# The feed-forward and gMLP stages of a two-layer encoder: one order per engine laid out at build time, 384-token tiles for the gMLP, norms from pair sums, weights in alternating blocks

**Profiler page.** One profiled execution on the slowest core, in us unless ns is written; L12 is line 12 of the kernel. 1 busy time (PEld: TensorE's weight loads), 2 busy tenths in 40 slices (PEclk: granted clock), 3 DMA queues, 4 the chain that ended last, 5 costly groups with the idle time before them and its releaser, 6 DMA issues.

```text
span 5308.8 us, 66752 instructions; the slowest of 8 cores (5271.0 to 5308.8 us)
## 1 busy us (share of the span) xinstructions
PE 3990.8 (75%) x23434; PEld 1978.4 (37%) x23606; DVE 1987.6 (37%) x2728; ACT 1899.2 (36%) x3318; POOL 1169.9 (22%) x1121
## 2 busy tenths in 40 slices
PE   6998446566777763699999995576666299999998
PEld 4454211111212221355555562232222155555555
DVE  2334255455444443222222223556456222222222
ACT  2332223345557560122222222545544322322322
POOL 1000032432232234111211112243234311111111
PEclk9999677788889886899999997788888699999999
DMA  9343801110110015721111116211114631111110
GB/s 166 115 144 92 122 8 40 39 39 3 39 40 3 33 32 68 119 60 31 36 54 31 52 28 110 54 58 48 40 40 80 115 50 46 36 47 38 36 51 22
DMA packets 269850, 301.18 MB, mean 57 GB/s; under 512 B 23116, under 2 KB 202456, under 8 KB 269528
## 3 DMA queue, kind: packets, MB, share of 16 engines
q0 software_dynamic: 135312, 86.92, 12.8%
q1 hardware_dynamic: 134216, 209.99, 12.2%
HBM read 270.15 MB, written 113.65 MB: 72 GB/s over the span
## 4 chain that ended last, share of the span: by engine, by line
PE 59%; issue 12%; DVE 11%; ACT 7%; DMA 5%; POOL 5%; SPq 0%; another core or an unknown queue 0%; DVEq 0%; POOLq 0%; ACTq 0%
PE ps L407 34%; PE ps L671 12%; ACT big L817 3%; POOL big L1426 3%; PE ps L558 2%; PE ps L540 2%; DVE big L1070 2%; PE ps L743 2%; DMA big<-x 2%; DVE big L1275 2%; POOL big L1410 1%; PE ps L560 1%; DVE big L1075 1%; DMA x<-big 1%; DVE big L1261 1%
## 5 line engine op out<-in xcount | busy, mean ns | idle before, releaser
L407 PE MATMUL ps<-big 128*128 128x384 bf16 (+4 forms) x12252 | 2250.3, 343 | 480.7 <-ACT big L960 129.0
L407 PEld LDWEIGHTS ps<-big 128*128 128x128 bf16 x12360 | 1181.5, 100 | 1513.3 <-issue 655.2
L1417 POOL TENSOR_TENSOR big<-big 128x512 f32<-128x512 f32 (+3 forms) x406 | 455.9, 1123 | 2288.4 <-DVE big L1056 2288.4
L913 ACT ACTIVATE big<-ps,big 128x512 bf16<-128x512 f32 (+3 forms) x1152 | 661.8, 667 | 515.2 <-PE ps L545 420.8
L1299 DVE TENSOR_TENSOR big<-ps,big 128x384 bf16<-128x384 f32 (+1 forms) x484 | 265.2, 551 | 1096.1 <-PE ps L407 987.3
L671 PE MATMUL ps<-big 128*128 128x384 bf16 (+1 forms) x3872 | 623.4, 324 | 0.0
L1056 DVE SCALAR_TENSOR_TENSOR big<-big,ps 128x512 f32<-128x512 f32 (+3 forms) x464 | 274.6, 601 | 802.3 <-PE ps L671 521.8
L960 ACT ACTIVATE big<-ps 128x384 f32<-128x384 f32 (+1 forms) x484 | 233.2, 486 | 814.4 <-PE ps L407 805.5
L671 PEld LDWEIGHTS ps<-big 128*128 128x128 bf16 x3872 | 378.9, 98 | 241.0
L1426 POOL TENSOR_TENSOR big<-big 128x512 f32<-128x512 f32 (+3 forms) x406 | 456.1, 1123 | 17.3 <-ACT big L806 17.3
L806 ACT ACTIVATE big<-big 128x384 f32<-128x384 f32 (+3 forms) x320 | 173.1, 548 | 763.2 <-DVE big L1056 604.3
(11 more groups left out here) (197 smaller groups left out, 2797.3 us busy)
## 6 DMA issues: line engine op xcount, KB each, us to landing
x<-big SPq DMA_DIRECT2D x24, 2048.0 KB, 8.3
big<-x SPq DMA_DIRECT2D x16, 2048.0 KB, 9.1
big<-x SPq DMA_DIRECT2D x20, 1536.0 KB, 7.5
big<-xp SPq DMA_DIRECT2D x32, 512.0 KB, 7.0
yp<-big SPq DMA_DIRECT2D x64, 256.0 KB, 2.1
big<-x POOLq DMA_DIRECT2D x20, 768.0 KB, 7.2
x<-big SPq DMA_DIRECT2D x10, 1536.0 KB, 5.9
big<-fg POOLq DMA_DIRECT2D x22, 512.0 KB, 25.4
```

The costliest lines, as they stand in the source:

```text
L407: i = mm(out, lhsT=lhs(kc), rhs=rhs(kc), start=(kc == first), stop=(kc == last))
L913: run(out=Pb[g % 4][:, e_, qlo:512], in_=bank(('s', g, e_))[:, qlo:512], func=AF.Exp, bias=biasb[t % 2][:, b, h:h + 1], scale=0.125).then_ ...
L1417: tt(out=(N.sbf if m == 7 else N.sacc)[:, 0:n], in0=(x[:, 0, 0:n] if m == 1 else N.sacc[:, 0:n]), in1=x[:, m, 0:n], op=ALU.add).then_inc(* ...
```

**Timings so far.**

| | before |
|---|---|
| time, median of 3 runs | 5494.76 us (5310.96 to 5723.27) |
| profiled execution, its own time | 5310.96 us |
| its span | 5308.8 us |
| PE busy, share of the span | 3990.8 us (75%) |
| DVE busy | 1987.6 us (37%) |
| ACT busy | 1899.2 us (36%) |
| POOL busy | 1169.9 us (22%) |
| chain that ended last | PE 59%, issue 12%, DVE 11%, ACT 7%, DMA 5%, POOL 5% |
| mean granted clock of the 8 cores | 0.871 to 0.874 |

**Computes.**

```python
D_MODEL, BATCH, SEQ, DEPTH = 1024, 8, 4096, 2
DEC_BATCH, DEC_SEQ = 8, 64
GMLP_CHUNK, GMLP_GROUPS, GMLP_DIM = 128, 8, 1024
MEM_LEN, MEM_HEADS, MEM_HEAD_DIM, MEM_DIM = 256, 4, 128, 512
D_FF = 2816
...
def layer_norm(x, g, b, out_dtype):
    xf = x.astype(jnp.float32)
    mu = jnp.mean(xf, axis=-1, keepdims=True)
    var = jnp.mean(jnp.square(xf - mu), axis=-1, keepdims=True)
    return ((xf - mu) * lax.rsqrt(var + LN_EPS) * g.astype(jnp.float32) + b.astype(jnp.float32)).astype(out_dtype)


def post_norm(x, y, g, b):
    return layer_norm(DEEPNORM_ALPHA * x.astype(jnp.float32) + y.astype(jnp.float32), g, b, x.dtype)
...
def gmlp_gate_inputs(x, w_in, b_in, g, b):
    z = jax.nn.gelu(x @ w_in + b_in, approximate=False)
    u, v = jnp.split(z, 2, axis=-1)
    return u, layer_norm(v, g, b, v.dtype)


def gmlp_spatial_prompt(v, w_s, b_s):
    bn, s_len = v.shape[:2]
    vb = v.reshape(bn, s_len // GMLP_CHUNK, GMLP_CHUNK, GMLP_GROUPS, GMLP_GROUP_DIM)
    w = w_s * jnp.tril(jnp.ones((GMLP_CHUNK, GMLP_CHUNK), w_s.dtype))
    mixed = jnp.einsum('gts,bnsgc->bntgc', w, vb) + b_s.T[None, None, :, :, None]
    return mixed.reshape(bn, s_len, GMLP_DIM)
...
def memory_attention(x, mk, mv, w_q, w_o):
    bn, t = x.shape[:2]
    q = (x @ w_q).reshape(bn, t, MEM_HEADS, MEM_HEAD_DIM)
    s = jnp.einsum('bthd,bmhd->bhtm', q, mk.astype(q.dtype), preferred_element_type=jnp.float32) * (MEM_HEAD_DIM ** -0.5)
    p = jax.nn.softmax(s, axis=-1)
    o = jnp.einsum('bhtm,bmhd->bthd', p.astype(q.dtype), mv.astype(q.dtype))
    return o.reshape(bn, t, MEM_DIM) @ w_o


def swiglu(x, w_gate, w_up, w_down):
    return (jax.nn.silu(x @ w_gate) * (x @ w_up)) @ w_down
...
def reference(...):
    for layer in range(DEPTH):
        if layer % 2 == 0:
            ...
        else:
            u, vn = gmlp_gate_inputs(yp, w_in_odd[o], b_in_odd[o], gmlp_norm_g[o], gmlp_norm_b[o])
            mix_p = (u * gmlp_spatial_prompt(vn, gmlp_w_s[o], gmlp_b_s[o])) @ w_out_odd[o]
        yp = post_norm(yp, mix_p, ln_g[layer, 0], ln_b[layer, 0])
        mk, mv = memory_kv(mem_prompt, mem_w_k[layer], mem_w_v[layer])
        yp = post_norm(yp, memory_attention(yp, mk, mv, mem_w_q[layer], mem_w_o[layer]), ln_g[layer, 1], ln_b[layer, 1])
        yp = post_norm(yp, swiglu(yp, ffn_w_gate[layer], ffn_w_up[layer], ffn_w_down[layer]), ln_g[layer, 2], ln_b[layer, 2])
```

**Modification.** The two hand-written lists are gone. `plan_rest` describes both feed-forwards and the gMLP stage as jobs, each with an engine, an estimated duration, a wished time, the jobs that it follows, and the PSUM banks that it takes and frees. `settle` plays them through once at build time and returns one list for each engine and the bank of every result; each engine walks through its own list. All 8 banks serve everything. Further:

- The gMLP stage works on the feed-forward's tiles of 384 tokens, and the 64 extra tokens share the last tile with 256 of the prompt.
- A norm: GpSimd adds neighbouring blocks in pairs (4 sums, 4 sums of squares, none depending on another), and 8 matmuls instead of 2 finish the sums. ScalarE instead of VectorE copies the mean and squares it.
- For the last norm of the gMLP stage GpSimd takes over the subtraction of the mean. After the norm before the memory attention GpSimd takes over scale and offset of the float32 copy.
- Gate and up weights lie in alternating blocks, so that the gMLP's weights, in four blocks, go where blocks of the last feed-forward tile are done with, and the second feed-forward's weights likewise.

```diff
+class PairNorm:
+
+    sq: list
+    sbf: list
+    qbf: list
+    mu: object
+    var: object
+
...
-FFN_TILES = [(i * 384, 384) for i in range(10)] + [(3840, 320)]
...
-def ffn_order(l):
-
-    out = []
-    n = len(FFN_TILES)
-    for i in range(n):
-        out.append(('ld', i))
...
-def gmlp_order():
...
+    def settle(self):
...
+                pick = None
+                if e == 'PE':
+                    starved = False
+                    for cand in sorted(ready[e]):
+                        need = len(jobs[cand[2]][4])
+                        if need == 0 or (not starved and need <= len(open_banks)):
+                            pick = cand
+                            break
+                        starved = True
+                    if pick is None:
+                        continue
...
+                elif e == 'ACT':
+                    pick = min(ready[e], key=lambda c: (c[0] + (TABLE_WORTH if jobs[c[2]][6] not in (None, table_now) else 0.0), c[1]))
+                else:
+                    pick = min(ready[e])
...
+TILES = [(i * 384, 384) for i in range(10)] + [(3840, 320)]
+NT = len(TILES)
+SMPT = NT - 1
+TABLE_WORTH = 4.0
+DMA_MB_US = 0.26
...
+def norm_jobs(o, ln, n, at, shared):
+
+    for j in range(4):
+        o.add('POOL', ('sa', ln, j), POOL_US(n), at + 1.0 * j, [('res', ln, 2 * j), ('res', ln, 2 * j + 1)] + [('st', p) for p in shared])
+        o.add('POOL', ('qa', ln, j), POOL_US(n), at + 1.0 * j + 0.5, [('sq', ln, 2 * j), ('sq', ln, 2 * j + 1)] + [('st', p) for p in shared])
+    o.add('PE', ('st', ln), PE_US(8, n), at + 4, [('qa', ln, j) for j in range(4)] + [('sa', ln, j) for j in range(4)],
+          banks=[('mean', ln), ('msq', ln)])
+    o.add('ACT', ('mu', ln), ACT_US(n), at + 4, [('st', ln)] + [('nrm', p, 1) for p in shared], frees=[('mean', ln)])
+    o.add('ACT', ('mm', ln), ACT_US(n), at + 4, [('st', ln)] + [('nrm', p, 1) for p in shared], frees=[('mean', ln)])
+    o.add('DVE', ('var', ln), DVE_US(n), at + 4, [('mm', ln)], frees=[('msq', ln)])
+    o.add('ACT', ('lnv', ln), ACT_US(n), at + 5, [('var', ln)], table='exp')
+    o.add('ACT', ('rstd', ln), ACT_US(n), at + 5, [('lnv', ln)], table='exp')
+    for h in range(2):
+        if ln[0] == 'G1':
+            o.add('POOL', ('sub', ln, h), POOL_US(4 * n), at + 5, [('mu', ln)])
+        else:
+            o.add('DVE', ('sub', ln, h), DVE_US(4 * n), at + 5, [('mu', ln)])
+        o.add('DVE', ('nrm', ln, h), DVE_US(4 * n), at + 6 + h, [('rstd', ln), ('sub', ln, h)])
+
...
+def residual_jobs(o, ln, m, n, at, after, shared):
+
+    o.add('DVE', ('res', ln, m), DVE_US(n), at, after, frees=[('proj', ln, m)])
+    o.add('ACT', ('sq', ln, m), ACT_US(n), at, [('res', ln, m)] + ([('qa', ln, m // 2 - 1)] if m >= 2 else [('qa', p, 3) for p in shared]))
...
+            t0 = at + f * 2.6
+            o.add('PE', ('g', l, i, f), PE_US(8, n), t0, [('lb', r), ('w', l, 'g', f // 2), ('u', l, i, f - 1) if f else ('u', l, i - 1, 21)], banks=[('g', l, i, f)])
+            o.add('PE', ('u', l, i, f), PE_US(8, n), t0 + 1.3, [('lb', r), ('w', l, 'u', f // 2), ('g', l, i, f)] + (prior if i == 0 else []), banks=[('u', l, i, f)])
+            o.add('ACT', ('sg', l, i, f), ACT_US(n), t0 + 1.4, [('g', l, i, f)] + ([('ht', l, i, f - 2)] if f >= 2 else [('ht', l, i - 1, 20 + f)] if i > 0 else []),
+                  frees=[('g', l, i, f)], table='silu')
+            o.add('DVE', ('ht', l, i, f), DVE_US(n), t0 + 2.7, [('sg', l, i, f), ('u', l, i, f)] + prior, frees=[('u', l, i, f)])
         for m in range(8):
+            o.add('PE', ('dn', ln, m), PE_US(22, n), at + 57.5 + 3.6 * m, [('ht', l, i, 18 if m == 0 else 21), ('u', l, i, 21), ('w', l, 'd', m // 2)], banks=[('proj', ln, m)])
+            residual_jobs(o, ln, m, n, at + 61 + 3.6 * m, [('dn', ln, m), ('ht', l, i, 21), ('lt', r)], old)
+        norm_jobs(o, ln, n, at + 62, old)
...
+    last = ('F0', SMPT)
+    fin = lambda f: [('u', 0, SMPT, f)]
+    for b in range(4):
+        o.add('POOL', ('w1', b), 1.5, base - 60 + b, fin(2 * b + 1), mb=2.1)
...
+            o.add('POOL', ('aff', ln0, c), n * 0.0016 + 0.15, at + 48 + 0.5 * c, [('xb', ln0, c)])
...
+def plan_rest():
+
+    o = Order()
+    ffn_weight_jobs(o, 0, 0, lambda j: None if j < 8 else [], lambda b: [])
+    ffn_jobs(o, 'F0', 0, 86)
+    gmlp_jobs(o, 950, 54)
+    tail = ('G1', SMPT)
+    w_free = {0: [('u1', SMPT, c) for c in range(4)], 1: [('u1', SMPT, c) for c in range(4, 8)],
+              2: [('v', SMPT, s, 0) for s in range(3)], 3: [('v', SMPT, s, 1) for s in range(3)],
+              4: [('wo', ('G0', SMPT), 7)], 5: [('wo', ('G0', SMPT), 7)], 6: [('gt', SMPT, 7), ('mix', SMPT, 7)], 7: [('wo', ('G0', SMPT), 7)],
+              8: [('wo', ('G0', SMPT), 7), ('tg', SMPT, 7)], 9: [('mo', tail, 7), ('vb', SMPT, 2, 1)], 10: [('mo', tail, 7), ('om1', SMPT, 3)]}
+    d_free = {0: [('mq', SMPT, 3)], 1: [('om1p', SMPT, 3)], 2: [('mo', tail, 7), ('nrm', tail, 1)], 3: [('nrm', tail, 1)]}
+    ffn_weight_jobs(o, 1, 1540, lambda j: w_free[j], lambda b: d_free[b])
+    ffn_jobs(o, 'F1', 1560, 86)
+    return o.settle()
+
+
+REST, PLACE, _ = plan_rest()
 
 
...
-        fg = view(0, (11, 8, 256), BF16); fu = view(45056, (11, 8, 256), BF16); fd = view(90112, (4, 22, 256), BF16)
+        gw = lambda j: view(j * 8192, (8, 256), BF16)
+        uw = lambda j: view(j * 8192 + 4096, (8, 256), BF16)
+        dw = lambda b: view(90112 + b * 11264, (22, 256), BF16)
...
-        win1 = view(0, (8, 2048), BF16)
+        w1 = [view(b * 8192, (8, 512), BF16) for b in range(4)]
...
+            def take(key, *by):
+                return claim(PLACE[key], key, *by)
+
+            for it in REST['PE']:
                 kind = it[0]
...
+                elif kind == 'st':
+                    ln = it[1]
+                    n = TILES[ln[1]][1]
+                    N = norm_of(ln)
+                    b6 = take(('mean', ln), ('act', ('mu', ln)), ('act', ('mm', ln)))
+                    b7 = take(('msq', ln), ('dve', ('var', ln)))
+                    for j in range(4):
+                        pe.wait_ge('pool', ('sa', ln, j))
+                        mm(b6[:, 0:n], lhsT=inv_b[:, :], rhs=N.sbf[j][:, 0:n], start=(j == 0), stop=(j == 3))
+                    for j in range(4):
+                        pe.wait_ge('pool', ('qa', ln, j))
+                        last = mm(b7[:, 0:n], lhsT=inv_b[:, :], rhs=N.qbf[j][:, 0:n], start=(j == 0), stop=(j == 3))
+                    last.then_inc(*pe.done(it))
...
+                elif kind in ('mu', 'mm'):
+                    ln = it[1]
+                    n = TILES[ln[1]][1]
+                    N = norm_of(ln)
+                    act.wait_ge('pe', ('st', ln))
+                    if LN_BEFORE[ln]:
+                        act.wait_ge('dve', ('nrm', LN_BEFORE[ln], 1))
+                    if kind == 'mu':
+                        act.e.copy(out=N.mu[:, 0:n], in_=bank(('mean', ln))[:, 0:n]).then_inc(*act.done(it))
+                    else:
+                        run(out=N.var[:, 0:n], in_=bank(('mean', ln))[:, 0:n], func=AF.Square).then_inc(*act.done(it))
...
+                if kind in ('sa', 'qa'):
+                    _, ln, j = it
+                    n = TILES[ln[1]][1]
+                    N = norm_of(ln)
+                    if LN_BEFORE[ln]:
+                        pool.wait_ge('pe', ('st', LN_BEFORE[ln]))
+                    for m in (2 * j, 2 * j + 1):
+                        pool.wait_ge(*(('dve', ('res', ln, m)) if kind == 'sa' else ('act', ('sq', ln, m))))
+                    if kind == 'sa':
+                        x = XT[run_ln(ln) % 2]
+                        tt(out=N.sbf[j][:, 0:n], in0=x[:, 2 * j, 0:n], in1=x[:, 2 * j + 1, 0:n], op=ALU.add).then_inc(*pool.done(it))
+                    else:
+                        tt(out=N.qbf[j][:, 0:n], in0=N.sq[0][:, 0:n], in1=N.sq[1][:, 0:n], op=ALU.add).then_inc(*pool.done(it))
...
+                elif kind == 'w1':
+                    b = it[1]
+                    pool.wait_ge('pe', ('u', 0, SMPT, 2 * b + 1))
+                    e.dma_start(out=w1[b], in_=rows('win1')[:, :, b * 512:(b + 1) * 512]).then_inc(*pool.landed(f'wt{b}', it))
```

More of the change, by code:

```diff
@@ new lines, with subs_of, run_of @@
+TILES = [(i * 384, 384) for i in range(10)] + [(3840, 320)]
[3 more added lines that the diff above has]
+DMA_MB_US = 0.26
+def subs_of(i):
+    return [(s, 64 if (i == SMPT and s == 2) else 128) for s in range(3)]
+def run_of(st, i):
+    return {'F0': 0, 'G': 11, 'F1': 22}[st] + i
+def norm_jobs(o, ln, n, at, shared):
[15 more added lines that the diff above has]
+        o.add('DVE', ('nrm', ln, h), DVE_US(4 * n), at + 6 + h, [('rstd', ln), ('sub', ln, h)])
@@ new lines @@
+PE_LAST, X_FREE, LN_BEFORE = {}, {}, {}
+for _i in range(NT):
+    PE_LAST[run_of('F0', _i)] = [('u', 0, _i, 21)]
+    PE_LAST[run_of('G', _i)] = [('u1', _i, c) for c in range(8)] + [('v', _i, s, h) for s in range(3) for h in range(2)]
+    PE_LAST[run_of('F1', _i)] = [('u', 1, _i, 21)]
```

(60 more changed lines are left out.)

1199 lines of the change are left out of this document (685 added, 514 removed), and 2 rows, old and new, of the table names.

**Effect.** The edit saved 8.8% of the run time.

| | before | after |
|---|---|---|
| time, median of all runs | 5494.76 us (5310.96 to 5770.31, 13 runs) | 4850.63 us (4844.86 to 5391.65, 11 runs) |
| ratio after to before | | 0.9124, 95% interval 0.9114 to 0.9135 |
| span of the profiled execution | 5308.8 us | 4849.1 us |

The change makes the kernel faster by 8.8%. Some executions of every kernel are disturbed on one die or both and longer; they are in the medians, but ratios and single times from here on leave them out, and stretches are read on cores that were not disturbed in them.

A forecast was written before the change was run, and what follows sets the result against it. TensorE was taken to bound the feed-forwards, and the order of work the gMLP stage. From 5309 us, 390 for the gMLP stage and 92 for the feed-forwards came off, giving 4827; forecast 4830 us, range 4660 to 5020 us.

The forecast's parts named there:

- TensorE bounds the feed-forwards, and a wait for ScalarE goes: Feed-forwards: TensorE busy 832 of 890 us; 57.0 us of gates waiting for the SiLU go in each, 114 us together.
- Six matmuls more in each norm: Feed-forward norms: six added matmuls cost 1 us per tile, 22 us in all, leaving a net gain of 92 us.
- The gMLP stage is bound by its order: gMLP stage with its boundaries, 1080 us: no engine bounds it, TensorE is busy 621 us; 390 us come off.
- the remainder: gMLP stage: TensorE's 621 us busy, somewhat fewer at a better clock, plus added matmuls and imperfect overlap, say 690 us.
- Pair sums and separate lists both let the next tile fill the waits: gMLP stage: TensorE's waits of 123.0 us for ScalarE's GELU and 141.2 us for GpSimd's running sums get filled.
- The boundaries between the stages shrink: Loading at both ends of the gMLP stage, TensorE busy 98 of 230 us, shrinks as freed blocks are refilled early.
- The rival: Whole kernel: badly fitting fixed lists make gMLP tiles a third longer, about 280 us, some 5590 us; chance of slower 0.03.

**Why the prediction was right, and where its terms were off.**

The prediction said 4830 us, and the kernel took 4844.86 to 4857.81 us. Its direction and mechanism hold. The main cause of the 8.8% is the order of the work: with one shared list and six banks in turn put back, and everything else of the change kept, the kernel took 0.975 of the time before instead of 0.912. That is 331 of some 460 us. With the banks alone parted as before it took 4858 to 4861 us, so the order is it and not the banks. That the sum came out within some 25 us is in part luck: 390 us were forecast for the gMLP stage with its boundaries and 321 came, 92 us were forecast for the feed-forwards and 143 came, and the two errors all but cancel.

**TensorE bounds the feed-forwards, and a wait for ScalarE goes.** Right in kind, too small in size. The prediction took off 57 us for each feed-forward, in which the gates wait for a SiLU behind a norm, and gave back 11 for added matmuls, 92 us net in all. Measured: 65.7 and 77.4 us, 143 us. The wait itself was 64.5 us per feed-forward; the 57.0 us came from a window that missed the last stop. And the prediction left out what follows a stop: after 6.3 idle us the granted clock stood at 0.50, and some 2.5 us more were lost each time, about 25 us per feed-forward. Tile by tile: 6.3 + 2.5 - 1.0 for six added matmuls is 7.8 us, and a tile went from 95.1 us on average (93.9 to 95.6) down to 87.1 us. The first feed-forward gained 12 us less than the second, for in its last tile TensorE stands 10.8 us before transposes of gMLP weights that the new order places between two down projections. That the stops came only from where the norm stood in the list is shown: with one shared list, its norm spread over the next gates and its eight scalings placed one behind each, the tiles were 87.1 and 89.7 us again and the kernel took 5044.81 us, in one run, instead of 5182.54.

**Six matmuls more in each norm.** The prediction charged 1 us per tile for the norm's 8 matmuls instead of 2. With running sums and 2 matmuls the tiles took 86.1 and 88.7 us, 1.0 us less. The tile of 87.1 us holds 536 matmuls of 384 columns, so 162.5 ns each. TensorE was busy in all of a 700 us stretch at the full clock, so at this rate the steady feed-forward has nothing left to gain but fewer or shorter matmuls. The Trainium skill, "TensorE: Matmul & The Clock Gate", section "Wait — 56ns, not 53.3ns?", puts the distance of back-to-back matmuls of N columns at N / 2.4 GHz plus about 2.5 ns, which for 384 columns is an estimate of 162.5 ns; this trace agrees.

**The gMLP stage is bound by its order.** Right, and over-sized: 390 us were forecast, 321 us came, between the last down projection of one feed-forward and the first of the next. The step that failed is the remainder: 690 us were to be left for the stage, with TensorE's busy time somewhat lower at a better clock. The clock did rise, from 0.80 to 0.92, but the busy time stayed at 645 us, because smaller tiles and longer norms brought more matmuls, 3700 instead of 3099 and 1.40 instead of 1.33 million columns (summed over the matmuls of both traces). And 136 us of idle time stayed with it, where the prediction left 69 for added matmuls and imperfect overlap together. The idle time is in waits of a few us, mostly for VectorE, fewer for ScalarE. By ScalarE's inverse deviations of v, one for each tile, a tile of 384 tokens takes 59.8 us on average (the 11 of them lie between 3160.4 and 3758.7 us; 63.4 us without the first, short interval), against 81.9 us before (109.2 us for 512 tokens) and 78.5 to 82.0 us with the shared list.

**Pair sums and separate lists both let the next tile fill the waits.** The prediction didn't part them. With running sums put back alone, the kernel lost 42 us. With one shared list for all engines, pair sums and smaller tiles kept, TensorE's wait for GpSimd's sums was 15 us instead of 141 us, but the gMLP tile gained at most 3 us against the kernel before (78.5 to 82.0 us for 384 tokens against 81.9): 80.5 us of waiting for VectorE's gate product stood there instead. Under that order the shorter norm gained little.

**The boundaries between the stages shrink**, since freed blocks are refilled early. Right, but only in part by the early loads: TensorE stood 99 us at the two boundaries before and some 23 us after, and with the late loads put back alone it stood 55 us and the kernel lost 50 us. The new order takes the rest.

**The rival**, fixed lists that fit the chip badly, did not come true but for the 10.8 us before the transposes. Moving work from VectorE and ScalarE to GpSimd, which the prediction did not price, brought nothing: with the moves undone the kernel took 4827.36 and 4835.07 us, some 15 to 25 us less. VectorE's operations slowed down beside GpSimd's subtraction, from 1.75 to 4.4 to 5.0 us.

The parts put back one at a time, 331 + 50 + 42 - 20 = 403 us, leave some 60 us of the 460 unassigned, if the parts can be added at all. The smaller gMLP tile was not tried by itself, and whether these 60 us are its share or that of parts working together stays open. It is also open whether another hand-written shared list would do as well in the gMLP stage as the order laid out at build time.

**What to carry to other kernels.**

When all engines walk through one list, look on the timeline of the second engine for a block of unrelated work that stands ahead of what the bounding engine needs next; spreading that block over the list, one piece behind each unit of work, won both feed-forwards back with a few moved entries. Removing a wait in such a list can move it to the next engine, as here from GpSimd's sums to VectorE's gate product, so judge by the tile's period and not by the wait that is gone. Count for each stop of TensorE also the slower matmuls behind it (here 2.5 us for a stop of 6.3 us), and before work is handed to GpSimd, check what it does to VectorE's operations at the same time, one by one and not by their mean.

**What the runs showed of the hardware that was not expected.**

- VectorE's multiplication and subtraction of 128x1536 float32 with two inputs took 1.75 us before and 1.77 us on average with the work moved to GpSimd undone. In the gMLP stage of the changed kernel, 12 of 60 of them took 4.4 to 5.0 us, each while GpSimd subtracted a tile of the same size. Beside GpSimd's scaling of 128x384 they took 1.75 us in seven of eight cases, and the scaling took up to 4.40 us instead of 0.66 us. The Trainium skill, "GPSIMD Engine Reference", section "Key points", says that GpSimd shares its SBUF interfaces with VectorE and contends with VectorE instructions that have two SBUF inputs. These are such instructions, and the trace agrees; which of the two engines lost the time differed between the two cases.
- A stop of 6.3 us cost 8.8 us: the granted clock fell from 1.00 to 0.50 and was back at 1.00 some 5 us after work went on (0.50 for 2.6 us, then 0.69 on average over 4.0 us, so at the lower level for about 2.5 us of them). In the kernel after, a feed-forward stretch of 700 us without a stop ran at 1.00 throughout.
